# Four buffers of high parts instead of six, and an eighth unit in the weight ring

## The diff under test

`NHIGH` goes from 6 to 4, and with it `AHEAD` from 5 to 3. The two buffers of 4 KB per partition that this frees make `RING` 8 instead of 7. The lists of places, the waits and the order of the other work follow from these constants; the seven halves split before the loop stay seven.

```diff
-RING = 7
+RING = 8
 QUARTERS = 8
 UW = 2048
 HW = UW // 2
-NHIGH = 6
+NHIGH = 4
 AHEAD = NHIGH - 1
```

## The program it belongs to

```python
a = rmsnorm(h, norm_mix)                                   # h: 512 x 2048, float32
hq, hf, hi, hg, aq, ak, av = split(a @ w_in)               # seven parts of 1024 columns
h = h + concat(hgrn2_mixer(hq, hf, hi, hg), chunk_attention(aq, ak, av)) @ w_out
u = rmsnorm(h, norm_ffn) @ w_up                            # 2 x 5632 columns
h = h + (silu(conv(u)[gate]) * conv(u)[val]) @ w_down      # causal, width 3
h = h + sigmoid(rmsnorm(h, norm_ple) @ w_ple_gate) * (p @ w_ple_proj)
out = rmsnorm(h, final_norm)
```

## Baseline

| | |
|---|---|
| time, median of 3 | 989.72 us (987.75 to 990.14) |
| profiled execution | 983.92 us |
| its span, slowest core | 982.1 us (others from 972.1) |
| PE, DVE, ACT, POOL busy | 917.2, 689.1, 572.8, 125.1 us |
| HBM read, mean rate | 239.77 MB, 245 GB/s over the span |
| high parts, L549 | 388 from the ring, 1056 ns each; 56 from spares |
| low parts, L841 | 388 in the ring, 1263 ns each; 56 in spares |

### Profiler output for the unedited kernel

How to read it: one execution, slowest core, us unless ns; L and a number is a source line. 1 busy time by engine, 2 the same in 40 slices (tenths; PEclk the granted TensorE clock), 3 DMA queues, 4 the chain that set the end, 5 groups by cost and what they waited for, 6 DMA issues and landing times.

```text
span 982.1 us, 10868 instructions; the slowest of 8 cores (972.1 to 982.1 us)
## 1 busy us (share of the span) xinstructions
PE 917.2 (93%) x4106; PEld 630.0 (64%) x4106; DVE 689.1 (70%) x759; ACT 572.8 (58%) x743; POOL 125.1 (13%) x93
## 2 busy tenths in 40 slices
PE   3899999999999999999999999999999998998775
PEld 2666777777888888888865555555555554555343
DVE  7885565765663423232269989889999999999887
ACT  5363455556221113212267788888888887976786
POOL 6300000000000000000000033333333332000013
PEclk9899999999999999999999999999999999998999
DMA  9973454655221235254799999999999999999991
GB/s 262 290 246 132 168 211 175 214 190 196 87 85 44 86 124 177 86 171 170 249 292 342 345 338 340 339 343 332 341 337 345 334 343 336 338 341 339 330 340 57
DMA packets 35374, 241.00 MB, mean 245 GB/s; under 512 B 4470, under 2 KB 4854, under 8 KB 7158
## 3 DMA queue, kind: packets, MB, share of 16 engines
q1 hardware_dynamic: 33872, 237.52, 71.1%
q10 hardware_dynamic: 1450, 2.80, 1.2%
HBM read 239.77 MB, written 0.52 MB: 245 GB/s over the span
## 4 chain that ended last, share of the span: by engine, by line
PE 53%; DVE 29%; DMA 9%; ACT 6%; issue 3%; ACTq 1%; SPq 0%; DVEq 0%
DVE ring_lo L841 21%; DMA ring<-in_weights 7%; PE bank L1211 6%; PE bank L1213 6%; PE bank L1212 6%; PE bank L1192 5%; PE bank L1194 5%; PE bank L1193 5%; PE bank L1225 4%; PE bank L1227 4%; PE bank L1226 4%; ACT w_hi L549 3%; DVE spare_lo L841 3%; ACT tap L672 2%; DVE a_lo L846 2%
## 5 line engine op out<-in xcount | busy, mean ns | idle before, releaser
L841 DVE TENSOR_TENSOR ring_lo<-ring,w_hi 128x1024 fp32r<-128x1024 f32 x388 | 475.1, 1263 | 178.5 <-ACT w_hi L549 177.1
L549 ACT ACTIVATE w_hi<-ring 128x1024 fp32r<-128x1024 f32 x388 | 391.7, 1056 | 238.1 <-PE bank L1213 107.7
L1225 PE MATMUL bank<-w_hi,n_hi 128*66 128x512 f32 x352 | 139.0, 395 | 0.5 <-DVE n_lo L1041 0.5
L1226 PE MATMUL bank<-w_hi,n_lo 128*66 128x512 f32 x352 | 138.3, 393 | 0.0
L1192 PE MATMUL bank<-a_hi,w_hi 128*128 128x512 f32 x256 | 105.3, 411 | 18.8 <-DVE ring_lo L841 14.4
L516 POOL TENSOR_TENSOR tap<-tap,tap 128x256 f32<-128x256 f32 x22 | 36.3, 1651 | 669.9 <-DVE tap L1051 669.9
L1227 PE MATMUL bank<-ring_lo,n_hi 128*66 128x512 f32 x292 | 114.9, 394 | 0.0
L1193 PE MATMUL bank<-a_lo,w_hi 128*128 128x512 f32 x256 | 101.8, 398 | 0.0
L1194 PE MATMUL bank<-a_hi,ring_lo 128*128 128x512 f32 x256 | 101.7, 397 | 0.0
L1211 PE MATMUL bank<-w_hi,a_hi 128*128 128x512 f32 x256 | 101.4, 396 | 0.0
L1212 PE MATMUL bank<-w_hi,a_lo 128*128 128x512 f32 x256 | 99.6, 389 | 0.0
(11 more groups left out here) (207 smaller groups left out, 1168.6 us busy)
## 6 DMA issues: line engine op xcount, KB each, us to landing
ring<-in_weights SPq DMA_DIRECT2D x191, 1024.0 KB, 17.5
spare<-in_weights SPq DMA_DIRECT2D x28, 1024.0 KB, 15.9
xs<-in_x SPq DMA_DIRECT2D x8, 512.0 KB, 11.6
ring<-in_weights SPq DMA_DIRECT2D x6, 512.0 KB, 17.2
bias<-in_bias ACTq DMA_DIRECT2D x1, 1056.0 KB
h<-in_x_own ACTq DMA_DIRECT2D x1, 528.0 KB
gain_row<-in_gain_rows ACTq DMA_DIRECT2D x1, 512.0 KB, 9.5
out_t<-h SPq DMA_DIRECT2D x4, 128.0 KB, 2.4
```

The source lines that it names most:

```text
L549: nc.scalar.activation(w_hi[n % NHIGH][:], raw(n), ACT.Copy).then_inc(hi_ready, 1)
L841: nc.vector.tensor_tensor(low_part(n), raw(n), w_hi[n % NHIGH][:].bitcast(F32), ALU.subtract).then_inc(lo_ready, 1)
L1225: nc.tensor.matmul(out, x_hi[:, kt, t0:t1], hi, start=kt == 0, stop=False)
L1226: nc.tensor.matmul(out, x_lo[:, kt, t0:t1], hi, start=False, stop=False)
```

## On the chip

Change in run time: -0.48%.

The changed kernel took 984.11 us (median), the kernel before 989.19 us beside it: ratio 0.9952, 95% interval 0.9931 to 0.9973, so 4.8 us faster by the ratio. The traced execution of the kernel before (983.92 us) was shorter than its timed ones (987.75 to 990.14 us), that of the change (983.28 us) was not; so this pair of traces differs by 0.6 us only, and cannot be read as the whole result.

The account below looks back on a forecast made before the run. The prediction took the weight stream as the bound from about 490 us to the last landing, TensorE before that. It summed -3.1 us (eighth unit) and +1.2 us (before saturation) to -1.9 us, 987.8 us, range 983 to 996.

Parts of the forecast that it names:

- The unit: Saturated weight stream: the eighth unit puts 1,024 KB more on the chip, so the stream ends 3.1 us earlier, the whole gain.
- The start: Before saturation: low part 7 also waits for the second key tile, 0.7 us; 0.5 us allowed in window part; +1.2 us.
- The stall per chunk: Up-projection: four buffers of lead make TensorE stall 0.3 to 0.5 us per chunk, 11.7 to about 12.1 us.
- The rival in which each chunk loses 1.3 us: Up-projection: 22 chunks lose 29 us, stream hides about 17, kernel about 1,000 us; only slower overall given a chance, 0.22.
- The stream hides that: Up-projection: four units of stream take 12.5 us, a chunk about 12.1 us, so the stall costs no time.
- The other side of the forecast: Whole kernel: the change is slower than before, chance 0.22; strongest way there a 1.3 us stall per chunk, about 1,000 us.
- The sum: Whole kernel: -3.1 us from the eighth unit and +1.2 us before saturation give -1.9 us, 987.8 us.

## Review

### Why the prediction was right, and where it was not

- **The main cause.** The end is set by the later of two runners: the weight stream, and the splitting and multiplying of its halves. The eighth unit brings the stream's end forward; the shorter lead (four buffers of high parts instead of six) puts the computation's end back. Where the stream ends later, the change is a gain: with six copies added to the weight queue to make the stream longer, the kernel before took 1020.11 us and the change 1016.04 us, while the shorter lead without the eighth unit took 1021.70 us. So the unit alone brings 5.7 us there; the 1.6 us by which the lead alone is slower are within the noise. Where the computation ends later, the change is a loss: in two later calls (series of runs on one chip, with both kernels side by side) it was 2.5 us and 1.4 us slower.
- **The first measurement.** That the stream ended later there too is the best reading of 989.19 to 984.11 us, and is not shown. For it speak that the traced execution of the change has a tail (from the landing of the last weight to the end) of 16.8 us, as every kernel had whose stream ended later (15.9 to 16.8 us), and that the last part of the stream, from the 100th MB on, took 410.6 and 412.7 us in the two traces of that call, against 406.9 to 407.9 us in later ones. But the chain of waits rests on the weight DMA on only five of the eight cores of the change, and that pair of traces differs by 0.6 us, not by 4.8.
- **The unit: 1 MB at 334 GB/s, 3.1 us, foreseen as the whole gain.** Right in mechanism and close in size. Counted from the end of the window part (the first stage), the 100th MB of the stream lands 3.0 us earlier in the first pair of traces (60.4 to 57.4), 2.7 us earlier in a later call when the ring grows from seven to eight units with four buffers, and 2.8 us later when it shrinks to six with six buffers. At the last weight a unit was 2.5 to 3.7 us. The Trainium skill, DMA: Bandwidth & Descriptors, Specifications, gives a limit of about 358 GB/s for a core's reading from HBM, half of what a stack gives its two cores. The first two traces show 328 to 343 GB/s, below that limit, in the stretches of 50 us from 500 to 950 us, with a DMA share of 0.99 to 1.00.
- **The start: 0.7 us for a second key tile, 0.5 us in the window part.** Neither confirmed nor refuted. Within one call the window part ended between 0.3 us earlier and 1.3 us later with four buffers than in the kernel before, and five traces with six buffers lie 1.6 us apart among themselves.
- **The stall per chunk of the up-projection (U): 0.3 to 0.5 us, 11.7 to 12.1 us.** A chunk took 11.62 us before and 11.86 us after (mean of the 21 gaps between the ends of the 22 chunks, median of the cores, alike in the traces of three calls), so the stall is 0.24 us, a little less than foreseen; 21 x 0.24 = 5.0 us over U, and U ended 5.2 to 5.7 us later after the window part. The rival in which each chunk loses 1.3 us and the kernel takes 1,000 us did not come.
- **"The stream hides that": the step that does not hold in general.** It was argued from the rate inside U, where four units take 12.5 us and a chunk 12.1 us. But what counts is whether the computation still catches up with the stream before the end. On the slowest core of the first call the kernel before does at 882 us, the change at 910 us; in two later calls, where the last weight of the kernel before landed 3 to 4 us earlier (467.1 and 467.7 us after the window part, against 471.0), the change caught up on none of its cores. There the tail grew from 16.0 to 20.3 us and from 15.9 to 21.3, and the change was 2.5 us and 1.4 us slower (ratios 1.0025 and 1.0019, intervals above 1). With four buffers and seven units the kernel was 3.0 us slower. The other side of the forecast thus came true in these calls, by a smaller price of the lead than was feared.
- **The sum: -1.9 us, measured -4.8 us.** The way was right in the first call and the size was short. That the way came true is in part luck: the sum has no term for how long the stream is in a call, and in the two later calls without copies the way was the other one. Where the stream surely binds, -4.1 us was measured. Of the unit's 5.7 us there, 3.7 are seen at the last weight, 0.4 in the tail and 0.3 at the end of the window part, in medians of the cores of one traced execution each; the timed runs go by the slowest core. Why it is more than 3.1 us is not settled.
- **Open.** Why the timed runs of the kernel before took 988 to 990 us in the first call, and medians of 979 to 981 us in the three later ones. No trace of so long a run was taken: the traced execution of that call, 983.92 us, had a stream that ended 3 to 4 us later than in later calls, and whether the longer runs had a longer stream still is inferred from the runs with a stream made longer, and not shown.

### What to carry to other kernels

Storage moved from the lead of a splitting stage to the ring of a stream pays only as long as the stream ends last: look in the chain for the moment when the computation catches up with the stream, and count how far the change puts it off. Here 5 us of later computation and 3 us of earlier stream lie so close that the sign hangs on a few microseconds of the stream's length. A tail after the last landing that grows says at once that the gain of the stream was not collected. A change of this size should be measured in more than one call: here the sign of 0.3% to 0.5% differed between them.

### What the runs showed of the hardware that was not expected

A copy of 1 MB from HBM to HBM in the weight queue, where the stream binds, made the kernel 6.7 us longer (40 us for six), about twice the 3.1 us of a load at 334 GB/s.

With the shorter lead TensorE kept its full clock better, although it waited more often. Busy time, clock and DMA by stretch, first of the kernel before and then of the change, both in the same later call (chip 2):

```profile
900.00:920.00 20.00, 18.09 (x67) 9.59 (x66) 17.88 (x17) 15.13 (x16) 0.94 (x1) 1.00 1.01 347
920.00:940.00 20.00, 16.20 (x59) 10.07 (x57) 18.45 (x21) 17.01 (x21) 0.18 (x1) 0.83 1.00 345
```

```profile
900.00:920.00 20.00, 18.36 (x66) 9.07 (x64) 19.67 (x19) 18.00 (x19) 0.00 (x0) 1.00 1.01 345
920.00:940.00 20.00, 17.17 (x64) 8.59 (x63) 19.44 (x23) 17.86 (x22) 1.78 (x1) 1.00 1.00 342
```

Between 920 and 940 us the granted clock is 0.83 (part of the stretch at 1.2 GHz, the rest at 2.4) before and 1.00 after. From 100 to 960 us the clock was halved for 11.9 us before and 3.4 us after, medians of the cores. So it was in all traces without copies: 11.9 to 17.1 us with six buffers, 3.4 to 6.3 us with four. It is no gain in itself: in this call the change is the slower one.
